# Making constants inside the first projection's phase, and a new order of its first loads and splits

### Which function is being tuned?

```python
def rope_tables(positions): ...   # cos and sin, first quarter of each head
hn = rms_norm(h, norm_mix[layer])
u, v, q, k, val = jnp.split(hn @ w_in_even, EVEN_SPLITS, axis=-1)
# spatial gating, in chunks of 128 positions, 8 groups of channels
u = jax.nn.gelu(u)
v = rms_norm(jax.nn.gelu(v), sgu_norm)
w = sgu_w * jnp.tril(ones)
a = u * (einsum('gts,bcsgd->bctgd', w, v) + sgu_b)
```

### What was edited?

The phase `setup` becomes a set of pieces that run inside the gate phase and use its `u` buffer as scratch and `av` for the table. The queue now starts with tile 0, the positions, the gain and the first piece of weights; the parameters of the gating, piece 1, tile 1 and piece 2 follow, and piece 3 waits for the first split as before. The first norm waits only for the gain. ScalarE squares tile 1 between its splits, and VectorE norms tile 1 between the rests of pieces 1 and 2; before, both were done in the first step, after all splits. GpSimd makes the masks in its first step. The unused identity `identb` and the store of zeros behind the output's rows are gone. The positions are laid out 16 to a partition instead of strided.

```diff
@@ -159,7 +159,6 @@
         with self.ctx:
             keep = lambda n, shape, dt=F32: self.ctx.enter_context(nc.sbuf_tensor(n, shape, dt))
             self.ident = keep("ident", [P, P])
-            self.identb = keep("identb", [P, P], BF16)
             self.masks = keep("masks", [P, 2, 3 * P], BF16)
             self.before = keep("before", [P, P], BF16)
             self.onesb = keep("onesb", [P, P], BF16)
@@ -203,7 +202,6 @@
                 "qk": [(None, self.w_in_qk[:, :, c:c + 512], c, 512, self.weights_in[4]) for c in (0, 512, 1024)],
                 "all": [(None, self.w_in_odd[:, :, c:c + n], c, n, self.weights_in[5]) for c, n in ((0, 512), (512, 512), (1024, 256))],
             }
-            setup(self)
             project_in(self, "gate")
             project_in(self, "qk")
             for layer in range(2):
@@ -220,86 +218,81 @@
 
 
 
-def setup(K):
-    nc, ps = K.nc, K.ps
-    with K.phase("s") as (sb, sem, block):
...
-        @block.sync
-        def _(sp):
-            with nc.allow_non_contiguous_dma("2048 positions, once"):
-                sp.dma_start(pos_i[:, :], K.x["positions"].rearrange("a (n p) -> p (a n)", p=P)).then_inc(pos_in, 16)
-            src, place, _, _, there = K.pieces["gate"][0]
-            sp.dma_start(place, src).then_inc(there, 16)
-            sp.wait_ge(made, 1)
-            sp.dma_start(K.out[T:T + P, :], zeros[:, :]).then_inc(stored, 16)
-            sp.wait_ge(sin_done, 2)
-            sp.dma_start(K.rope_d.rearrange("(n p) c -> p n c", p=P), table[:, :, :]).then_inc(stored, 16)
-            sp.wait_ge(stored, 32)
...
-            own_.link(g.memset(zeros[:, :], 0.0))
-            g.sem_inc(made, 1)
...
+def setup(K, sem, scratch, table):
+
+
+    nc = K.nc
+    at = [0]
+
+    def part(*shape):
+        n = shape[0] * (shape[1] if len(shape) > 1 else 1)
+        at[0] += n
+        flat = scratch[:, at[0] - n:at[0]]
+        return flat.rearrange("p (a b) -> p a b", a=shape[0]) if len(shape) > 1 else flat
+    ang, turns, rest = (part(NT, HALF) for _ in range(3))
+    pos, inv, quarter, pos_i = part(NT), part(HALF), part(1), part(NT).bitcast(I32)
+    table = table[:, 0:NT * ROT].rearrange("p (n c) -> p n c", n=NT)
+    pos_in, own, pool_own, tab, sin_done, stored = (sem(f"s_{n}") for n in
+        ("pos_in", "own", "pool_own", "tab", "sin_done", "stored"))
+    chains = {}
+
+    def load(sp):
+        sp.dma_start(pos_i, K.x["positions"].rearrange("a (p n) -> p (a n)", p=P)).then_inc(pos_in, 16)
+
+    def store(sp):
+        sp.wait_ge(sin_done, 2)
+        sp.dma_start(K.rope_d.rearrange("(p n) c -> p n c", p=P), table).then_inc(stored, 16)
+
+    def identities(g):
+        own_ = chains[0] = Chain(g, pool_own)
+        own_.link(g.memset(K.ident[:, :], 0.0))
+        own_.link(g.affine_select(out=K.ident[:, :], in_=K.ident[:, :], compare_op=ALU.not_equal, fill=1.0,
+                                  base=0, pattern=[[-1, P]], channel_multiplier=1))
+
+    def masks(g):
+        own_ = chains[0]
+        own_.link(g.memset(K.masks[:, :, :], 0.0))
...
+    def angles(v):
+        own_ = Chain(v, own)
+        v.wait_ge(pos_in, 16)
+        own_.link(nc.vector.tensor_copy(pos, pos_i))
+        own_.link(nc.vector.memset(quarter, np.pi / 2))
+        for c in range(HALF):
+            own_.link(nc.vector.memset(inv[:, c:c + 1], float(np.float32(THETA) ** np.float32(-2.0 * c / ROT))))
...
+        own_.link(nc.vector.tensor_scalar(rest, rest, 3.1415925, -3.1415925, ALU.min, ALU.max))
+        nc.vector.scalar_tensor_tensor(ang, rest, -1.0, rest, ALU.mult, ALU.max).then_inc(tab, 1)
+
+    def sines(a):
+        a.wait_ge(tab, 1)
+
+        nc.scalar.activation(table[:, :, 0:HALF], ang, ACT.Sin, scale=-1.0, bias=quarter).then_inc(sin_done, 1)
+        nc.scalar.activation(table[:, :, HALF:ROT], rest, ACT.Sin).then_inc(sin_done, 1)
+    return load, store, identities, masks, angles, sines, stored
@@ -362,7 +355,10 @@
         vn_done, mixed, gated = Count(sem("vn_done")), Count(sem("mixed")), Count(sem("gated"), 1)
         ready, power_set = sem("ready"), sem("power_set")
         ws_turned, ws_out = sem("ws_turned"), sem("ws_out")
-        params = 1 + 2 * qk_too + 3 * gating
+        params = 2 * qk_too + 3 * gating
+        gain_in, ident_set = sem("gain_in"), sem("ident_set")
+        if gating:
+            load_positions, store_table, identities, masks, angles, sines, table_stored = setup(K, sem, u, av)
         tp = ps[:, 0:D]
         junk = ps[:, 3584:4096]
         mix = ps[:, 3072:3072 + SGU]
@@ -429,27 +425,36 @@
                     store(s.plus(-1))
                     if s.plus(1).within(NT):
                         load_cs(s.plus(1))
+            def load_piece(n):
+                src, place, _, _, there = pieces[n]
+                sp.dma_start(place, src).then_inc(there, 16)
             sp.sem_inc(stored.sem, stored.credit)
             sp.wait_ge(ready, 1)
             s0, s1 = Step(0, 0, 2), Step(0, 1, 2)
             load(s0)
-            sp.dma_start(gain[:, :], K.x["norm_mix"][layer:layer + 1].broadcast_to([P, D])).then_inc(par_in, 16)
+            if gating:
+                load_positions(sp)
+            sp.dma_start(gain[:, :], K.x["norm_mix"][layer:layer + 1].broadcast_to([P, D])).then_inc(gain_in, 16)
             if qk_too:
                 for i, name in enumerate(("qn_dil", "kn_dil") if even else ("qn_swa", "kn_swa")):
                     sp.dma_start(qk_gain[:, i, :], K.x[name].broadcast_to([P, HD])).then_inc(par_in, 16)
                 load_cs(s0)
                 load_cs(s1)
             if gating:
+                load_piece(0)
                 sp.dma_start(v_gain[:, :], K.x["sgu_norm"].broadcast_to([P, SGU])).then_inc(par_in, 16)
                 sp.dma_start(ws[:, :, :], K.x["sgu_w"].rearrange("a g t c -> t (a g) c")).then_inc(par_in, 16)
                 sp.dma_start(bs[:, :], K.x["sgu_b"].rearrange("a g t -> (a g) t")).then_inc(par_in, 16)
-            load(s1)
+            if not gating:
+                load(s1)
             if gating:
-                for n, (src, place, _, _, there) in enumerate(pieces[1:]):
-                    if n == 2:
-
-                        sp.wait_ge(w_low, 1)
-                    sp.dma_start(place, src).then_inc(there, 16)
+                load_piece(1)
+                load(s1)
+                load_piece(2)
+
+                sp.wait_ge(w_low, 1)
+                load_piece(3)
+                store_table(sp)
 
                 sp.wait_ge(w_low, G)
                 sp.dma_start(K.w_in_qk, K.x["w_in_even"].rearrange("a (p k) n -> p (a k) n", k=DK)[:, :, 2 * SGU:2 * SGU + 2 * DW]
@@ -459,6 +464,8 @@
             looped(sp, NT, 2, 2, step, head=1)
             if qk_too:
                 store(Step(NT // 2 - 1, 1, 2))
+            if gating:
+                sp.wait_ge(table_stored, 16)
 
         @block.scalar
         def _(a):
@@ -502,7 +509,7 @@
                     nc.scalar.activation(qk_[:, b, c0:c0 + wd], bank(gi), ACT.Copy).then_inc(act_out.sem, 1)
 
             def step(s):
-                if s.plus(1).within(NT):
+                if s.plus(1).within(NT) and not (gating and isinstance(s.n, int) and s.n == 0):
                     square(s.plus(1))
                 group_out(s, 0)
                 group_out(s, 1)
@@ -520,17 +527,28 @@
             for piece in pieces[:early]:
                 split(piece)
             square(Step(0, 0, 2))
+            if gating:
+                sines(a)
+                split(pieces[0])
+                early = 1
             if part == "qk":
                 split(pieces[1])
                 early = 2
             turn_out(Step(0, 0, 2))
+            if gating:
+                split(pieces[1])
+                square(Step(0, 1, 2))
+                early = 2
             for piece in pieces[early:]:
                 split(piece)
-            looped(a, NT, 2, 2, step)
+            looped(a, NT, 2, 2, step, head=1 if gating else 0)
 
         @block.gpsimd
         def _(g):
             own_ = Chain(g, pool_own, K.tick)
+            if gating:
+                identities(g)
+                g.sem_inc(ident_set, 1)
             own_.link(g.memset(power[:, :], -0.5))
             g.sem_inc(rms_x.sem, rms_x.credit)
 
@@ -553,6 +571,8 @@
             def step(s):
                 if s.plus(1).within(NT):
                     rms_tile(s.plus(1))
+                if gating and isinstance(s.n, int) and s.n == 0:
+                    masks(g)
                 if gating:
                     alone(g, sum_v, s.n + 1, K.tick)
                     rms(own_, rv[:, :], ssv[:, :], SGU, rms_v)
@@ -609,6 +629,8 @@
                                               start=True, stop=True)
                     mm.then_inc(mixed.sem, 1)
             pe.sem_inc(turned.sem, turned.credit)
+            if gating:
+                pe.wait_ge(ident_set, 1)
             turn(Step(0, 0, 2))
             if gating:
                 pe.wait_ge(par_in, 16 * params)
```

(44 more changed lines are left out.)

### What does the profiler show before the change?

How to read it: one execution, slowest core, us unless ns; L and a number is a source line. 1 busy time by engine, 2 the same in 40 slices (tenths; PEclk the granted TensorE clock), 3 DMA queues, 4 the chain that set the end, 5 groups by cost and what they waited for, 6 DMA issues and landing times. The chain is left out here.

```text
span 2952.9 us, 50507 instructions
## 1 busy us (share of the span) xinstructions
PE 2631.7 (89%) x15111; PEld 2220.0 (75%) x15112; DVE 1788.4 (61%) x3193; ACT 1259.3 (43%) x2370; POOL 635.3 (22%) x843
## 2 busy tenths in 40 slices
PE   5999979996988976999996799699979968999997
PEld 4999968885867875888885688578868857777775
DVE  4222246665766658668773677588843357786673
ACT  3222232222872114667663322188821115665663
POOL 1000013331110001333332233211100002333332
PEclk9999989997998987999998899899989978999999
DMA  7111112213446635678874455332145415998895
GB/s 244 53 57 55 41 55 76 81 69 135 146 142 229 233 119 192 249 285 330 325 265 159 174 177 181 127 131 90 66 140 206 157 57 190 312 370 267 264 304 126
DMA packets 173641, 507.81 MB, mean 172 GB/s; under 512 B 52184, under 2 KB 79840, under 8 KB 148576
## 3 DMA queue, kind: packets, MB, share of 16 engines
q1 hardware_dynamic: 140512, 417.15, 38.9%
q0 software_dynamic: 33024, 89.37, 10.7%
HBM read 391.27 MB, written 141.36 MB: 180 GB/s over the span
## 5 line engine op out<-in xcount | busy, mean ns | idle before, releaser
L1756 PE MATMUL ps<-moe_parts,moe_xT 128*128 (+1 forms) x2232 | 548.7, 403 | 23.0 <-issue 23.0
L1756 PEld LDWEIGHTS ps<-moe_parts,moe_xT 128*128 128x128 f32 x2232 | 422.8, 193 | 114.8 <-issue 25.8
L1895 DVE TENSOR_TENSOR moe_parts<-expert_w,moe_parts 128x1024 fp32r<-128x1024 f32 x384 | 449.9, 1219 | 65.3 <-ACT moe_parts L1836 46.6
L591 PE MATMUL ps<-in_gate_w,in_gate_hnT 128*128 128x384 f32 (+1 forms) x1536 | 317.8, 365 | 7.4 <-DVE in_gate_w L714 7.4
L591 PEld LDWEIGHTS ps<-in_gate_w,in_gate_hnT 128*128 128x128 f32 x1536 | 277.2, 189 | 37.4 <-issue 7.5
L1836 ACT ACTIVATE moe_parts<-expert_w 128x1024 fp32r<-128x1024 f32 x256 | 263.2, 1056 | 84.9 <-issue 46.5
L1169 PE MATMUL ps<-out_w,out_catT 128*128 128x512 f32 x1260 | 295.2, 393 | 2.5 <-ACT out_catT L1222 2.4
L1756 PE MATMUL ps<-moe_parts,moe_hidT 128*128 (+1 forms) x1116 | 281.8, 402 | 2.6 <-ACT out_w L1857 2.6
L1169 PEld LDWEIGHTS ps<-out_w,out_catT 128*128 128x128 f32 x1260 | 234.4, 188 | 51.7 <-issue 3.2
L591 PE MATMUL ps<-in_qk_w,in_qk_hnT 128*128 128x512 f32 x1152 | 267.4, 392 | 1.3 <-ACT in_qk_hnT L481 1.3
L591 PEld LDWEIGHTS ps<-in_qk_w,in_qk_hnT 128*128 128x128 f32 x1152 | 216.4, 189 | 46.2 <-issue 1.7
(11 more groups left out here) (273 smaller groups left out, 4193.2 us busy)
## 6 DMA issues: line engine op xcount, KB each, us to landing
expert_w<-in_w_gate SPq DMA_DIRECT2D x64, 1024.0 KB, 8.8
expert_w<-in_w_up SPq DMA_DIRECT2D x64, 1024.0 KB, 11.4
expert_w<-in_w_down SPq DMA_DIRECT2D x64, 1024.0 KB, 6.4
hn_d<-out_hn SPq DMA_DIRECT2D x32, 512.0 KB, 2.6
out_w<-y_d SPq DMA_DIRECT2D x32, 512.0 KB, 6.2
in_gate_xt<-in_x SPq DMA_DIRECT2D x16, 512.0 KB, 3.6
in_qk_xt<-in_x SPq DMA_DIRECT2D x16, 512.0 KB, 3.7
att_k<-k_d SPq DMA_DIRECT2D x64, 128.0 KB, 3.0
```

The lines of the kernel that those rows point to most:

```text
L591: last = nc.tensor.matmul(bank(gi), hnT[:, s.slot(2), a, k, :], w[:, b, k, c0:c0 + wd], start=(a + b + k == 0), stop=(a == 1 and k == DK - 1))
L1756: last = nc.tensor.matmul(out, left[:, a, k, :], right(b, k), start=(a + b + k == 0), stop=(a == 1 and k == K_ - 1))
L1895: nc.vector.tensor_tensor(parts[:, j, 1, at], K.expert_w[:, j, at], parts[:, j, 0, at].bitcast(F32), ALU.subtract).then_inc(done, 1)
```

### What were the times without the change?

| | us |
|---|---|
| median of 3 runs | 2958.97 (2952.75 to 2959.86) |
| the profiled execution's own time | 2955.11 |
| its span in the profile | 2952.9 |
| TensorE matmul busy | 2631.7 (89%) |
| VectorE busy | 1788.4 (61%) |
| ScalarE busy | 1259.3 (43%) |
| GpSimd busy | 635.3 (22%) |

### What did the forecast say?

Bound: a start-up chain ending in tile 2's turn, set by VectorE's fourth weight split. With that split ending at 38.2 us, the 6 MB load goes out 10.4 us earlier than at 48.61: 2958.97 - 10.4 = 2948.6 us, range 2943.5 to 2953.5.

### Faster or slower?

Change in run time: -0.4%.

The changed kernel takes 2942.82 us (median of 6 runs, 2937.12 to 2945.06). Six runs of the kernel before now have a median of 2954.51 us (2947.44 to 2959.86), so the three runs known ahead of the prediction (2958.97) had come out high. The ratio is 0.996, with a 95% interval of 0.9948 to 0.9972: 11.7 us less, between 8.3 and 15.4.

What follows compares the result with a forecast made beforehand.

Steps and rivals of the forecast that it cites:

- the level it was taken from: Whole kernel before the change: 2958.97 us, from which the prediction took 10.4 us to reach 2948.6.
- The end moves with the fourth split, and tile 2 follows the big load: Start-up of the gate phase: VectorE's fourth weight split releases the 6 MB load, issued 10.4 us earlier, with tile 2 behind.
- The fourth split at 38.2 us: VectorE's queue in the start-up: from 19.7 us, 18.0 of splits, rest and norm plus 0.5 of hand-offs end at 38.2.
- 0.5 us of hand-offs: VectorE's start-up queue: allowance of 0.5 us added to 18.0 us of splits, tile 0's rest and tile 1's norm.
- Tile 2's way through the queue: From the 6 MB load's issue to tile 2 squared: 21.6 us, 48.61 to 70.25 before, with tile 2 simply following.
- TensorE starts some 11 us earlier and waits about 4 us, later work shifts unchanged: TensorE in the gate phase: products start some 11 us earlier, about 4 us wait at tile 2's turn, later work unchanged.
- The other side: Gate phase: GpSimd's masks double 15.5 us of VectorE work, TensorE's clock costs 3 us; about 2967 us, slower, chance 0.02.

### Why was the prediction wrong, though its gain was nearly right?

**The main cause.** The kernel is faster because its start-up chain is shorter: the first projection's steady stream, and all behind it, begins 9.6 us earlier (next phase at 387.39 us instead of 397.00). What that chain ends in is tile 2, whose rows are queued behind a 6 MB load that goes out only when the fourth weight split is done; that load goes out 9.13 us earlier (39.48 instead of 48.61). That tile 2 is the limit was shown by loading it ahead of the 6 MB: in the changed kernel the next phase then began at 382.75 us, 4.3 us better from the same start, and in the kernel before 1.6 us better. About half of the gain is the merged phase: with the constants in a phase of their own again, and all else as changed, the next phase began at 392.36 us. In that kernel the 6 MB went out at 44.09 us, so the load's other 4.5 us are no part of the merging: 3.1 us are a shorter making of the constants (that phase ended at 10.78 us instead of 13.84), and 1.5 us the new order of loads and splits, which was not tried alone. The kernel before without the zeros and the second identity ended its constants 1.0 us earlier, and its next phase began 1.1 us later, at 398.13 us, since tile 2 took longer behind the load.

The 9.6 us add up from the traces: 9.13 from the earlier load, 2.28 more since tile 2 came through the queue faster, less 1.58 between its turn and the gating product behind it, where TensorE's products ran slower, and less 0.24 that the merged phase costs from there to its end (313.13 us instead of 312.89).

**The miss: the level it was taken from.** The prediction took 10.4 us off 2958.97, the median of three runs, and gave 2948.6, from 2943.5 to 2953.5. The step that failed is this first term. The kernel before has a median of 2954.51 over six runs, 4.5 us lower, and scatters from 2947.44 to 2959.86; later sets of 14 and 19 runs had medians of 2954.46 and 2954.21. From 2954.51 the same sum gives 2944.1, 1.3 us above the measured time. The time of 2942.82 lies 0.7 us under the range. The forecast of 10.4 us less stands beside 11.7 measured (8.3 to 15.4) and 9.6 in the changed stretch. The range of 5 us to either side held the error of the sum but not that of the level. That the sum came so near is partly luck: its load was 1.3 us too early, tile 2 came 2.3 us sooner behind it than assumed, and 1.8 us of losses stood nowhere in it.

**"The end moves with the fourth split, and tile 2 follows the big load": right, within 2 us.** With tile 2 loaded ahead of the 6 MB no wait was left at its turn, in the changed kernel and in the one before. TensorE's first product moved almost as far (9.52 us), so the two traces alone could not tell these two apart. The end did not follow the load in every kernel: with tile 1 squared and normed behind all splits the load went out 2.14 us earlier and the turn of tile 2 came 0.17 us later, and without the zeros and the second identity the load went out 1.28 us earlier and the turn came 0.45 us earlier.

**The fourth split at 38.2 us: 1.3 us too early.** The load went out at 39.48. VectorE's first rest of a weight split began at 20.13 instead of 19.7, as the first rows were issued at 1.26 and not at 0.8 us. Then came what the sum had only as 0.5 us of hand-offs: VectorE stood for 1.22 us ahead of tile 1's norm, since GpSimd's addition of two single columns, 0.19 us without a split beside it, took 3.34 us while VectorE split a piece of weights. The last 0.3 to 0.4 us are the two rests beside the masks, 7.03 us against 6.62 with the masks later.

**Tile 2's way through the queue, taken as fixed: it is not.** The sum let tile 2 arrive 21.6 us after the big load's issue; it took 19.36. In one execution each of four variants of the two kernels, with the same rows right behind the same load, it took 21.65, 19.55, 21.78 and 22.09 us. This 2.3 us made up for the late split, and for more.

**"TensorE starts some 11 us earlier and waits about 4 us, later work shifts unchanged": mis-sized, and a term was missing.** TensorE's products began 9.52 us earlier, since they waited for GpSimd's select over the gating weights, which took 5.29 us beside a split instead of 1.10. The wait was 2.27 us, and behind it the next 48 products took 10.06 us instead of 8.60, at a mean granted clock of 0.86 over 62 to 74 us, so part of that stretch ran at the lower of TensorE's two levels, 1.2 and not 2.4 GHz; in 65 to 67 us the clock is 0.50. The sum had this 1.5 us nowhere. It is most of why tile 2's turn moved by 11.43 us and the end of the phase by 9.6. The Trainium skill, "TensorE: Matmul & The Clock Gate" (Part 1: The HAM clock gate), says that 1.2 GHz is the default and that activity releases 2.4 GHz. The traces agree: with tile 2 loaded ahead, and so without a wait, the clock over the same stretch was 1.00 and the products took 8.60 us. A wait alone does not bring it about, though: ahead of tile 1's turn the kernel before waited 2.54 us, and its next 48 products took 8.60 us at a clock of 1.00.

**The other side: masks that double VectorE's splits.** This did not come about. The masks cost VectorE 0.4 us; it is GpSimd that paid, 9.36 us for six selects that take 2.90 us behind the splits. The Trainium skill, "SBUF — State Buffer" (SBUF: two separate sides), calls the port pair shared by the two engines an "exclusive lock", "not a bandwidth split", held for a whole instruction. The trace agrees: GpSimd's single-column addition ended at 30.06 us, just after the weight split beside it (25.59 to 30.01), and two of the selects, begun beside a split each, ended at 36.24 and 39.61 us, just after these splits (35.99 and 39.46).

### What carries over to other kernels?

When a start-up is made shorter, look for the first transfer that was queued behind a large one and ask what releases that large one: here 9.5 us of earlier TensorE work bought only as much as the rows of tile 2 allowed, and two moved lines were worth another 4 us. A stall that grows may cost its length and then a stretch of lower clock: without the zeros and the second identity TensorE started 1.26 us earlier, its wait for tile 2 grew from 1.41 to 2.27 us, the products behind it from 8.60 to 10.17, and the phase ended 1.1 us later. Take a forecast of a difference from the trace of the stretch, and give the level it is added to a width of its own from the runs' scatter.

### What was not expected of the hardware?

- The same pair of loads, 6 MB and tile 2 behind it, needed 19.36, 19.55, 21.64, 21.65, 21.78 or 22.09 us from the first issue to the use of tile 2, in six executions. In the four with over 21 us the DMA engines had all but finished before: in the last 1 us ahead of that use they moved 26 to 36 GB/s at a busy share of 0.06 to 0.09, and one engine of 16 alone would give 0.06. In the two with under 20 us they moved 385 and 399 GB/s to the end. These two are also those where the next transfer, the first store of `val`, was issued soonest, 9.5 and 10.0 us behind the big load; in the others it was 10.9 to 12.8 us. What sets the time stays open: no run moved this store alone.
- A wait of TensorE of 1.31 or 1.41 us at tile 2's turn was followed by 48 products in 8.60 us; waits of 2.27 (twice), 2.35 and 3.33 us by 10.06, 10.17, 10.10 and 10.13 us. The price was near 1.5 us each time, whatever the length. But the length does not decide it. Ahead of tile 1's turn the kernel before waited 2.54 us, and the same kernel with tile 2 loaded ahead 2.71 us, and both times the 48 products took 8.60 us with a granted clock of 1.00 in 49 to 62 us. What tells the two cases apart stays open. In the kernel before:

```profile
51.13 1.16 PE L579 MATMUL ps<-ident,in_gate_xt 128*128 128x128 f32 x8 [2.54 <-DVE in_gate_xt L642]
...
52.04 8.60 PE L591 MATMUL ps<-in_gate_w,in_gate_hnT 128*128 128x384 f32 x48
```

- VectorE's splits slow GpSimd far more than the reverse: the select over the gating weights took 5.29 us beside a split and 1.10 us in the kernel before, and TensorE's first product in the changed kernel waited for it (26.24 us, released by GpSimd).
- At the start the clock's row and the work disagree. In the kernel before TensorE's first eight transposes took 1.97 us (1.16 at tile 1's turn) and its first 48 products of 512 columns 12.82 us (11.17 for tile 1), with no wait shown inside them and a granted clock of 1.00. So the durations are the surer sign here, and why they were longer stays open.
